# A two-layer hybrid encoder step: low weight halves in one GpSimd call, x saved earlier, xlo moved by 64 bytes

### What is the reference?

```python
h = rms_norm(x, g_mix)
(aq, ak, av, bq, bk, bv, ccq, cckv, ckr, dq, dk, dv, dfl) = jnp.split(h @ w_in, offs, axis=-1)
...
x = x + jnp.concatenate([oa, ob, oc, od], axis=-1) @ w_out
x = x + jnp.square(jax.nn.relu(rms_norm(x, g_mlp) @ w_up)) @ w_down
x = x + (ple.astype(x.dtype) @ w_ple) * jax.nn.sigmoid(rms_norm(x, g_ple) @ w_ple_gate)
```

### What does the change do?

The low half of a tail unit is made by one GpSimd subtraction of 1024 columns instead of four of 256. `xlo` begins 64 bytes lower, directly behind `xhi`. The four stores that save x to HBM are issued from load 5 of a layer on, instead of from load 12 (`N_UP`, the number of units of group A's `w_in`).

```diff
-        xlo = sb("xlo", [128, KB, TOK], f32r, at + 4 * KB * TOK + 64)
-        assert at + 8 * KB * TOK + 64 <= top[0]
+        xlo = sb("xlo", [128, KB, TOK], f32r, at + 4 * KB * TOK)
+        assert at + 8 * KB * TOK <= top[0]
...
-        SAVE_AT = N_UP
+        SAVE_AT = RING + 1
...
                 def lower_half(u4, s):
                     hold(hi_ready, l * HL + N_WU + RING * u4 + s + 1)
-                    for c in range(0, 1024, LO_COLS):
-                        last = nc.gpsimd.tensor_tensor(wlo[:, s, c:c + LO_COLS], ring[:, s, c:c + LO_COLS],
-                                                       whi[:, s, c:c + LO_COLS].bitcast(f32), ALU.subtract)
-                    last.then_inc(lo_ready, 1)
+                    nc.gpsimd.tensor_tensor(wlo[:, s, :], ring[:, s, :], whi[:, s, :].bitcast(f32), ALU.subtract)\
+                        .then_inc(lo_ready, 1)
```

### What did one profiled run look like?

How to read it: one execution, slowest core, us unless ns; L and a number is a source line. 1 busy time by engine, 2 the same in 40 slices (tenths; PEclk the granted TensorE clock), 3 DMA queues, 4 the chain that set the end, 5 groups by cost and what they waited for, 6 DMA issues and landing times.

```text
span 3577.5 us, 60466 instructions
## 1 busy us (share of the span) xinstructions
PE 3363.4 (94%) x20676; PEld 3027.4 (85%) x20676; DVE 1320.8 (37%) x2287; ACT 1125.6 (31%) x1614; POOL 2246.8 (63%) x2989
## 2 busy tenths in 40 slices
PE   7998988999999999999979998889999999999988
PEld 5776755699999999999967776556999999999988
DVE  5334544473031130324352345444620413204162
ACT  2333322333333333333333332223333333333332
POOL 4554200089888898888765542002987988878875
PEclk9999998899999999999989999989999999999999
DMA  5333322145444444544353333222444545444433
GB/s 158 113 113 104 115 60 75 48 139 154 153 143 153 146 153 153 143 152 148 118 143 108 115 93 115 57 75 75 142 153 145 151 153 143 157 149 147 153 125 124
DMA packets 295723, 453.09 MB, mean 127 GB/s; under 512 B 36336, under 2 KB 111345, under 8 KB 294833
## 3 DMA queue, kind: packets, MB, share of 16 engines
q1 hardware_dynamic: 295328, 448.66, 41.1%
q0 software_dynamic: 144, 0.87, 0.1%
HBM read 435.54 MB, written 14.06 MB: 126 GB/s over the span
## 4 chain that ended last, share of the span: by engine, by line
PE 84%; DVE 7%; issue 4%; ACT 2%; DMA 1%; POOL 1%; SPq 1%; DVEq 0%; ACTq 0%; POOLq 0%
PE ps L688 19%; PE ps L689 19%; PE ps L687 18%; PE ps L785 5%; PE ps L748 5%; PE ps L751 4%; PE ps L773 4%; PE ps L750 3%; PE ps L854 1%; DMA ring<-in_w_in 1%; DVE ssq L1357 1%; ACT prob L1122 1%; PE ps L889 1%; PE ps L823 1%; DVE xhi L1307 1%
## 5 line engine op out<-in xcount | busy, mean ns | idle before, releaser
L650 POOL TENSOR_TENSOR wlo<-ring,whi 128x256 fp32r<-128x256 f32 x2400 | 1826.0, 794 | 908.9 <-ACT whi L1107 908.3
L1107 ACT ACTIVATE whi<-ring 128x1024 fp32r<-128x1024 f32 x600 | 636.2, 1061 | 1391.6 <-PE ps L689 1391.3
L687 PE MATMUL ps<-xhi,wlo 128*128 128x320 f32 x2560 | 790.4, 309 | 11.6 <-issue 11.6
L688 PE MATMUL ps<-xlo,whi 128*128 128x320 f32 x2560 | 795.9, 311 | 0.0
L689 PE MATMUL ps<-xhi,whi 128*128 128x320 f32 x2560 | 791.4, 309 | 0.0
L689 PE MATMUL ps<-hhi,whi 128*128 128x320 f32 x2176 | 674.1, 310 | 0.0
L687 PE MATMUL ps<-hhi,wlo 128*128 128x320 f32 x2176 | 661.6, 304 | 2.4 <-DVE plel L1630 2.4
L636 POOL TENSOR_TENSOR rlo<-ring,whi 128x256 fp32r<-128x256 f32 (+2 forms) x576 | 417.1, 757 | 379.7 <-ACT whi L1091 379.5
L688 PE MATMUL ps<-hlo,whi 128*128 128x320 f32 x2048 | 629.8, 308 | 0.0
L687 PEld LDWEIGHTS ps<-xhi,wlo 128*128 128x128 f32 x2560 | 485.7, 190 | 15.0 <-issue 13.4
L688 PEld LDWEIGHTS ps<-xlo,whi 128*128 128x128 f32 x2560 | 483.0, 189 | 1.0 <-issue 0.4
(11 more groups left out here) (240 smaller groups left out, 3194.4 us busy)
## 6 DMA issues: line engine op xcount, KB each, us to landing
ring<-in_w_up SPq DMA_DIRECT2D x256, 512.0 KB, 3.7
ring<-in_w_down SPq DMA_DIRECT2D x256, 512.0 KB, 3.6
ring<-in_w_in SPq DMA_DIRECT2D x120, 512.0 KB, 3.6
ring<-in_w_out SPq DMA_DIRECT2D x64, 512.0 KB, 3.9
ring<-in_w_ple_gate SPq DMA_DIRECT2D x64, 512.0 KB, 3.6
xsave<-x SPq DMA_DIRECT2D x8, 640.0 KB, 5.6
x<-xsave SPq DMA_DIRECT2D x8, 640.0 KB, 5.0
ring<-in_w_in SPq DMA_DIRECT2D x16, 288.0 KB, 2.9
```

Of the source, the lines that this page charges most:

```text
L650: last = nc.gpsimd.tensor_tensor(wlo[:, s, c:c + LO_COLS], ring[:, s, c:c + LO_COLS], whi[:, s, c:c + LO_COLS].bitcast(f32), ALU.subtract)
L687: mm(out, lo[:, k, cols], xh, start=start, stop=False)
L688: mm(out, hi[:, k, cols], xl, start=False, stop=False)
L1107: A(whi[:, s, :], ring[:, s, :], ACT.Copy).then_inc(hi_ready, 1)
```

### How fast was the old version?

| | before |
|---|---|
| time, median of 3 runs (lowest to highest) | 3583.39 us (3579.3 to 3602.99) |
| the profiled execution's own time | 3579.3 us |
| its span in the trace | 3577.5 us |
| TensorE busy (PE) | 3363.4 us, 94% |
| weight loads (PEld) | 3027.4 us, 85% |
| VectorE busy (DVE) | 1320.8 us, 37% |
| ScalarE busy (ACT) | 1125.6 us, 31% |
| GpSimd busy (POOL) | 2246.8 us, 63% |
| wlo subtraction, L650 | x2400, 794 ns each |

### What did the forecast say?

From the end of attention on, matrix products on TensorE were taken to bound the kernel. 3583 us plus 58 us of VectorE delays less 3 us for saves and xlo gave 3638 us, range 3578 to 3720 us.

### Did it help?

New time over old: 1.0057, so slower.

| | before | after |
|---|---|---|
| time, median | 3588.77 us (15 runs) | 3608.14 us (15 runs) |
| ratio to before, 95% interval | | 1.0057 (1.0044 to 1.0069) |
| span of the profiled execution | 3577.5 us | 3607.4 us |
| GpSimd busy | 2246.8 us | 1899.8 us |
| VectorE busy | 1320.8 us | 1417.3 us |

A forecast was written before the change was run, and what follows sets the result against it.

The forecast's parts named there:

- A cheaper call frees time that nobody waits for.: Per weight unit GpSimd makes the low half in 2.83 us, then idles 0.63 us; a cheaper call was to gain nothing.
- A 2.8 us call leaves a gap of 0.63 us, for one or two VectorE operations.: In the MLP's up half, VectorE gets only that gap per unit but has 12 operations per eight units, so falls behind.
- the price of 24 us for the eight up halves: In the eight up halves VectorE falls behind and TensorE waits perhaps 3 us each, 24 us.
- The prediction's other side: Two VectorE operations fit every gap, up halves lose nothing, splits little, and earlier saves give 5 us a layer: 3580 us.
- A call and four splits per unit in front of each MLP, 14 us.: In front of each MLP a unit needs about 4.4 us against 3.46: eight units, 7 us, twice, 14 us.
- the prediction's premise that with short pieces VectorE gets a turn after each: Beside 0.7 us GpSimd pieces VectorE gets a turn after each; beside a 2.8 us call, only the 0.63 us gap.
- 24 splits before each gate product, 20 us.: Before each gate product TensorE already waits 9.7 us for squares; the 24 splits end some 10 us later: 20 us.
- The earlier saves and the moved xlo, -3 to 0 us.: Earlier saves of x land in 5.6 us beside loads, and the moved xlo costs nothing: -3 to 0 us.
- The terms of 58 us: The sum of three losses: 14 us before the MLPs, 20 us before the gate products, 24 us in the up halves.

### Why was the prediction right in its direction and wrong in its reasons?

The main cause: the single GpSimd call ends 0.42 us earlier than the four pieces did, and the weight load that waits for it is then issued 0.39 us ahead of TensorE's branch back to the start of its MLP loop instead of 0.03 us behind it. The 16 KB block of instructions that comes after a taken branch then starts 2.6 to 3.0 us after the branch, near the end of that 512 KB load, instead of 1.0 us (once 2.1). Each of the six taken branches lasts 5.0 to 5.4 us instead of 3.3 to 3.6 (once 4.4), TensorE stands idle 3.3 to 3.6 us instead of 1.7 to 1.9 (once 2.75), and behind it its granted clock is down (at the first of the six 0.72 over 6 us, 12 matmuls at 0.27 us instead of 0.145). With the loads alone held back by 1.07 us, by 16 semaphore increments on SyncE, the kernel took 3592.5 us against 3608.1 (ratios to before 1.0022 and 1.0057), and with the branch back taken once a layer instead of three times 3585.7 us. Before was at 3588.8 us, and before with the single call alone at 3604.5. The rest of the loss, about 7 us, lies before the gate product, where VectorE's splits wait for the longer call.

The Trainium skill, "Runtime: NRT & Kernel Launch", section "Instruction fetch mechanics", says that a taken branch whose target isn't in the current window of two pages forces a DMA fetch before execution goes on. The trace agrees: 83 ns for the branches that fall through, 3.3 us and more for those taken, with a 16 KB block behind each.

**"A cheaper call frees time that nobody waits for."** This is the step that failed first: the prediction put the earlier end of the low half at nothing. TensorE didn't wait for it, but the next weight load is issued on it, and moving that load moved it in front of the branch's fetch. GpSimd's busy time fell by 347 us and the kernel lost 13 us at the six branches (the ratio of 1.0057 less the 1.0022 that stays with the load held back, give or take 9 us; by the medians of the two it is 15.7 us, and by the MLP loops in their two profiles 19.4).

**"A 2.8 us call leaves a gap of 0.63 us, for one or two VectorE operations."** The call took 2.41 us and left 1.05 us, and the operation that had waited for it and the two behind it, at 0.48 us each, all start in that gap. VectorE needs 3.5 us for a block instead of 2.85, and has 7 us. So the price of 24 us for the eight up halves, 3 us each, was mis-sized: it is near nothing. With the load held back, but the call in place, the loop from its first to its last branch took 678.6 us in layer 0 and 680.7 in layer 1, against 677.6 and 678.8 before. The prediction's other side, that VectorE's operations fit the gap and the kernel takes 3580 us, had this step right and missed the time for want of the same term, the branch.

**"A call and four splits per unit in front of each MLP, 14 us."** It measured about nothing in layer 0: the first branch back came at 975.6 us against 976.3. With the four pieces a pair of VectorE splits there had taken 7.96 us, and it ended as a run of pieces without gaps ended; with the single calls the longest pair took 3.2 us. The row of 7.96 us spoke against the prediction's premise that with short pieces VectorE gets a turn after each.

**"24 splits before each gate product, 20 us."** The mechanism was right, the size three times too large: the two stretches from the end of the MLP loop to the end of the layer grew from 139.4 to 142.0 and from 138.9 to 142.9 us, 6.6 us in both. A pair of splits that meets a call takes up to 3.2 us, but the pairs that meet none take 0.67 to 1.02 us instead of 1.64 to 1.87 beside the small pieces. TensorE's wait for the squares grew only from 9.5 and 9.7 to 10.5 us, and it waited 1.4 us more for splits in each stretch. The Trainium skill, "SBUF — State Buffer", section "SBUF: two separate sides", states that the shared port pair is an exclusive lock: of a VectorE operation with two SBUF inputs and a GpSimd operation that reads SBUF, the one that starts first has it for the whole instruction. The trace agrees: in the up half VectorE's hhi, which reads t twice, started 0.68 us into a call, took 2.18 us instead of 0.52, and ended 0.35 us behind the call.

**"The earlier saves and the moved xlo, -3 to 0 us."** Borne out within the noise: with these two alone the ratio to before was 1.0000 (0.9983 to 1.0017), which is 0 us, give or take 6.

Of the forecast of 55 us more, 20 came. The terms of 58 us measured about 7, and the other 13 us are of a term that the sum didn't have. Slower was right for the gate's 7 us; that the kernel lost as much as 20, and that 3608 us lies so well inside the range, owes more to the missing term than to the named ones, and that is luck.

### What carries over to other kernels?

An engine with slack still times whatever is released by its end: before making it faster, follow its semaphore to the transfers behind it, and ask what they will then run beside. In a loop, look at the row of the branch: where it takes microseconds, as here, an instruction fetch may be on the path, and either fewer turns (two groups a turn took 22 us off the changed kernel, though not below the one before) or a load that starts just behind the branch and not just ahead of it helps. Two groups a turn with the four small pieces was not run. A releaser named for a gap is only what ended last; check that it belongs to the work that waited.

### What did the runs show of the hardware that was not expected?

- The start of the 16 KB instruction block depends on some tenths of a microsecond: with the 512 KB load issued 0.00 to 0.68 us behind the branch it started 0.9 to 1.1 us after the branch in all but two cases (1.39 and 2.09), with the load 0.17 to 0.20 us ahead of it 1.4 to 2.2 us, and with 0.39 us ahead 2.4 to 3.0 us.
- How long TensorE stood idle at these places didn't settle alone whether its granted clock fell. Behind gaps under 1.8 us it stayed at 1.00 in all eight cases, and behind those of 2.7 us and more it fell in 20 of 21 (0.89 to 0.94 over 30 us in after); the one at which it stayed at 1.00, with the single call alone, was a gap of 3.43 us. Of the fifteen gaps of 1.8 to 2.2 us over before and the kernels with the saves and xlo alone, with the memsets and with the increments, it fell behind seven, the shortest 1.80 us, and not behind the other eight, the longest 2.18 us.
- Six memsets of 8 columns behind a GpSimd call delayed its semaphore by 0.22 us in all, though each memset's own row has 104 ns (median); 16 semaphore increments on SyncE took 1.07 us, 8 took 0.5.
